# Triangular inverse: levels one to four on 32x32 diagonal blocks at four corners of the array instead of 64x64 blocks at two

## What was changed

In levels one to four each 64x64 matmul is replaced by two 32x32 matmuls on its diagonal blocks, so a head takes four of them, one on each of the four diagonal 32x32 corners of the array, for each of the three products. The fifth level keeps two 64x64 matmuls a head. Since only the diagonal blocks of the banks are written now while the copies read whole banks, six banks are cleared first: four by VectorE (memset), two by ScalarE (a copy scaled by zero). The first product and the first update wait for the cleared banks.

```diff
--- before.py
+++ after.py
@@ -1387,6 +1387,8 @@
         ks_done, r_ready, u_done, u_ready, s_done, s_ready, o_done = (sem(n) for n in (
             "ks_done", "r_ready", "u_done", "u_ready", "s_done", "s_ready", "o_done"))
         state_in, cleared = sem("state_in"), sem("inv_cleared")
+        banks_clear, banks_clear0 = k.sig["crossed"].sem, k.sig["crossed"].take(4)
+        p_clear, p_clear0 = k.sig["grown"].sem, k.sig["grown"].take(2)
         sig = k.sig
         squared, squared0 = sig["squared"].sem, sig["squared"].take(5)
         gated, gated0 = sig["added"].sem, sig["added"].take(5)
@@ -1452,6 +1454,12 @@
         def item(n, u):
             return 3 * (n - 1) + u
 
+        def corners(n):
+
+            if n == LEVELS:
+                return [(rs, slice(0, HALF)) for rs in both]
+            return [(slice(32 * r, 32 * r + 32), slice(32 * (r % 2), 32 * (r % 2) + 32)) for r in range(4)]
+
         def p_bank(j):
             return b[1 + j % 2]
 
@@ -1545,13 +1553,13 @@
                     pe.wait_ge(xy_ready, j - 2)
                 else:
                     pe.wait_ge(x0_ready, 3)
-                    pe.wait_ge(v_ready, 3)
+                    pe.wait_ge(p_clear, p_clear0 + 2)
                 if j >= 2:
                     pe.wait_ge(w_ready, j - 1)
                 bank = by64(p_bank(j))
                 for h in range(heads_of[u]):
-                    for rs in both:
-                        last = pe.matmul(bank[rs, h, :], lt[u][rs, h, :], x[u][rs, h, :], start=True, stop=True)
+                    for rs, cs in corners(n):
+                        last = pe.matmul(bank[rs, h, cs], lt[u][rs, h, cs], x[u][rs, h, cs], start=True, stop=True)
                 last.then_inc(p_done, 1)
 
             def update(j):
@@ -1562,13 +1570,14 @@
                 else:
                     pe.wait_ge(k_ready, 3)
                     pe.wait_ge(at_done, 3)
+                    pe.wait_ge(banks_clear, banks_clear0 + 4)
                 bx, by = (by64(t) for t in xy_banks(j))
                 for h in range(heads_of[u]):
-                    for rs in both:
-                        pe.matmul(bx[rs, h, :], y[u][rs, h, :], w[u][rs, h, :], start=True, stop=True)
+                    for rs, cs in corners(n):
+                        pe.matmul(bx[rs, h, cs], y[u][rs, h, cs], w[u][rs, h, cs], start=True, stop=True)
                 for h in range(heads_of[u]):
-                    for rs in both:
-                        last = pe.matmul(by[rs, h, :], w[u][rs, h, :], y[u][rs, h, :], start=True, stop=True)
+                    for rs, cs in corners(n):
+                        last = pe.matmul(by[rs, h, cs], w[u][rs, h, cs], y[u][rs, h, cs], start=True, stop=True)
                 last.then_inc(xy_done, 1)
 
             def off(c):
@@ -1798,6 +1807,8 @@
                 keys(u)
             dve.wait_ge(gcol_exp, 1)
             run(dve.tensor_scalar(gcol[:], gcol[:], -1.0, None, ALU.mult))
+            for bank in (b[3], b[4], b[5], b[6]):
+                dve.memset(bank[:], 0.0).then_inc(banks_clear, 1)
             k.ada_dve(dve, 8)
             for j, (n, u) in enumerate(steps):
                 dve.wait_ge(p_done, j + 1)
@@ -1929,6 +1940,9 @@
             exps(2)
             first(1)
             values(2)
+            act.wait_ge(v_ready, 3)
+            for bank in (b[1], b[2]):
+                act.activation(by128(bank), k.ident[:].unsqueeze(1).to_broadcast([P, 4, P]), ACT.Copy, scale=0.0).then_inc(p_clear, 1)
             first(2)
             k.ada_act(act, 8)
             for j, (n, u) in enumerate(steps):
```

## The program it belongs to

```python
kb = k * beta[..., None]
lower = jnp.where(strict, jnp.einsum('bhncd,bhnsd->bhncs', kb, k) * jnp.exp(jnp.where(strict, diff, 0.0)), 0.0)
m = lower + jnp.eye(C, dtype=jnp.float32)          # C = 64
u = lax.linalg.triangular_solve(m, v * beta[..., None], left_side=True, lower=True, unit_diagonal=True)
w = lax.linalg.triangular_solve(m, kb * jnp.exp(gc)[..., None], left_side=True, lower=True, unit_diagonal=True)
```

## Where the time went without the edit

| | us |
|---|---|
| median of 3 runs (lowest to highest) | 1640.88 (1639.87 to 1643.61) |
| the profiled execution's own time | 1642.35 |
| its span in the trace | 1640.5 |
| TensorE busy (share of the span) | 1564.6 (95%) |
| weight loads of TensorE | 1322.8 (81%) |
| VectorE | 1147.0 (70%) |
| ScalarE | 960.0 (59%) |
| stretch 221.60 to 279.00, the 15 steps: TensorE, VectorE, ScalarE busy | 55.20, 10.35, 16.28 of 57.40 |
| the same stretch: granted clock, DMA share, GB/s | 0.97, 0.72, 244 |

### One profiled run, no edit

One profiled execution on the slowest core, in us unless ns is written; L12 is line 12 of the kernel. 1 busy time (PEld: TensorE's weight loads), 2 busy tenths in 40 slices (PEclk: granted clock), 3 DMA queues, 4 the chain that ended last, 5 costly groups with the idle time before them and its releaser, 6 DMA issues.

```text
span 1640.5 us, 25574 instructions
## 1 busy us (share of the span) xinstructions
PE 1564.6 (95%) x10437; PEld 1322.8 (81%) x10437; DVE 1147.0 (70%) x1264; ACT 960.0 (59%) x1176; POOL 106.7 (7%) x193
## 2 busy tenths in 40 slices
PE   6999889989999998999889999999999999999997
PEld 4898467869999987996867888888888888888885
DVE  4785631685444545437678888888888888888887
ACT  3564323555334435327757777777777777777775
POOL 2220100000000000000021010100001010000021
PEclk9999999999999999999999999999999999999999
DMA  9820986479553467369339999999999999999995
GB/s 344 236 78 33 353 290 211 151 231 239 154 148 108 156 206 257 105 216 362 103 126 368 364 370 377 363 385 360 378 372 367 386 357 385 361 373 362 370 380 189
DMA packets 268971, 450.05 MB, mean 274 GB/s; under 512 B 12793, under 2 KB 125818, under 8 KB 268846
## 3 DMA queue, kind: packets, MB, share of 16 engines
q1 hardware_dynamic: 264312, 433.72, 76.5%
q0 software_dynamic: 3632, 13.11, 2.0%
q10 hardware_dynamic: 902, 1.50, 0.3%
HBM read 423.78 MB, written 24.51 MB: 273 GB/s over the span
## 4 chain that ended last, share of the span: by engine, by line
PE 46%; DVE 2%; DMA 1%; ACT 1%; issue 0%; SPq 0%; DVEq 0%; ACTq 0%
PE bank L469 14%; PE bank L471 14%; PE bank L470 14%; PE bank L2886 1%; DMA slot_rows<-gate_rows_far 1%; DVE w_lo_late L3126 1%; PE bank L2860 1%; PE bank L2870 0%; PE bank L2808 0%; ACT w_hi_late L2974 0%; DVE raw L3265 0%; PE bank L2801 0%; DVE raw L3259 0%; DVE xT L3254 0%; PE bank L2945 0%
## 5 line engine op out<-in xcount | busy, mean ns | idle before, releaser
L3126 DVE TENSOR_TENSOR w_lo_late<-raw,w_hi_late 128x2048 fp32r<-128x2048 f32 x262 | 598.5, 2290 | 102.1 <-ACT w_hi_late L2974 100.7
L2974 ACT ACTIVATE w_hi_late<-raw 128x2048 fp32r<-128x2048 f32 x262 | 502.6, 1918 | 156.9 <-PE bank L471 156.9
L469 PE MATMUL bank<-w_hi_late,hg_hi 128*128 128x512 f32 (+1 forms) x768 | 292.4, 381 | 1.7 <-ACT hg_hi L2991 0.9
L471 PE MATMUL bank<-w_hi_late,hg_lo 128*128 128x512 f32 (+1 forms) x768 | 289.4, 377 | 0.0
L470 PE MATMUL bank<-w_lo_late,hg_hi 128*128 128x512 f32 (+1 forms) x768 | 289.4, 377 | 0.0
L340 DVE TENSOR_TENSOR w_lo_main<-raw,w_hi_main 128x2048 fp32r<-128x2048 f32 (+1 forms) x50 | 112.4, 2248 | 89.4 <-ACT w_hi_main L332 89.4
L469 PEld LDWEIGHTS bank<-w_hi_late,hg_hi 128*128 128x128 f32 x768 | 144.6, 188 | 30.8 <-DVE w_lo_late L3126 1.2
L471 PEld LDWEIGHTS bank<-w_hi_late,hg_lo 128*128 128x128 f32 x768 | 144.6, 188 | 29.3
L470 PEld LDWEIGHTS bank<-w_lo_late,hg_hi 128*128 128x128 f32 x768 | 144.7, 188 | 28.0
L469 PE MATMUL bank<-w_hi_late,act_hi 128*128 128x512 f32 x352 | 142.1, 404 | 0.5 <-DVE w_lo_late L3126 0.3
L471 PE MATMUL bank<-w_hi_late,act_lo 128*128 128x512 f32 x352 | 139.6, 397 | 0.0
(11 more groups left out here) (563 smaller groups left out, 2777.7 us busy)
## 6 DMA issues: line engine op xcount, KB each, us to landing
raw<-in_moe_w_gate SPq DMA_DIRECT2D x88, 1024.0 KB, 7.3
raw<-in_moe_w_up SPq DMA_DIRECT2D x88, 1024.0 KB, 7.3
raw<-in_moe_w_down SPq DMA_DIRECT2D x88, 1024.0 KB, 6.1
ada_delta<-in_ada_w SPq DMA_DIRECT2D x32, 1024.0 KB, 7.8
raw<-in_gdn_w_in SPq DMA_DIRECT2D x16, 1024.0 KB, 9.7
raw<-in_ada_w SPq DMA_DIRECT2D x12, 1024.0 KB, 7.0
slot_rows_far<-zero_row SPq DMA_DIRECT2D x1, 12288.0 KB, 37.8
raw<-in_ffn_w_gate SPq DMA_DIRECT2D x22, 512.0 KB, 4.6
```

Source lines behind the costliest of these rows:

```text
L469: pe.matmul(out, w_hi, x_hi, start=start, stop=False)
L471: return pe.matmul(out, w_lo, x_hi, start=False, stop=stop)
L2974: act.activation(k.w_hi[:, m % SPL, :], k.raw[:, k.slot(m), :], ACT.Copy).then_inc(k.hi_ready, 1)
L3126: dve.tensor_tensor(k.w_lo[:, m % SPL, :], k.raw[:, k.slot(m), :], k.w_hi[:, m % SPL, :], ALU.subtract).then_inc(k.raw_split, 1)
```

## Timing with the edit

The kernel now needs 1.6% more time.

The changed kernel takes 1666.22 us (1665.41 to 1669.54) beside 1640.38 us (1639.87 to 1643.61) for the kernel before in the same comparison: a ratio of 1.0162, with a 95% interval from 1.0149 to 1.0176. It is slower by 25.8 us, and outside the range of the prediction. The profiled execution took 1666.89 us, its span is 1665.2 us.

What follows compares the result with a forecast made beforehand. The prediction took TensorE to bound the 15 loop steps; 240 products of a head saving 46 ns each give 11 us, less 1 us for instruction stalls, for 1631 us, range 1625 to 1643 us.

Steps and rivals of the forecast that it cites:

- a gain of 11 us in the array: Levels one to four of the loop: 240 products of a head, each 46 ns shorter, save 11 us.
- instruction stalls: In the loop: twice as many instructions must be fetched while the weight tiles load, priced at 1 us.
- TensorE bounds the loop: The 15 loop steps: TensorE is busy for nearly all of their 57.4 us; ScalarE and VectorE wait for it.
- the loop's length passes to the end: After the loop: everything there waits for it, so the gain of 11 us passes to the end.
- four corners overlap: Products in levels one to four: two rounds of four records, so a head costs about 70 instead of 116 ns.
- the clearing is hidden: Before the loop: ScalarE idles 2.74 us and VectorE 6.21 us, against about 1.2 and 2.4 us of new work.
- the tile loads delay the instructions: In the loop: instructions must be fetched while weight tiles load, part of the 1 us taken off for stalls.
- The contrary case: Loop records leave no faster than 29 ns: a head costs 232 ns, loop grows 28 us, 1668 us; slower had chance 0.18.

## Afterwards

### Why the prediction was wrong

The prediction forecast 1631 us, a gain of 11 us in the array less 1 us for instruction stalls. The kernel took 1666.22 us, 25.8 us more than before.

The main cause is TensorE's instruction supply. The change doubles the matmuls of levels one to four, 480 more, and their instructions are brought in by DMA in 16 KB blocks of about 64 float32 matmuls each: the loop needs 18 of them instead of 10. In the changed loop they start 4.31 us apart while the array is through with such a block of 32x32 products in about 1.3 us (128 records at 10 ns). TensorE stands in eleven waits, 26.4 us together, in the midst of groups of matmuls without a semaphore, and each ends 2.3 to 2.9 us after a block started. With the 64x64 matmuls merely cut in two, so with the count doubled but with no 32x32 corners and no cleared banks, the kernel was slower in the same way: a ratio of 1.0146 (1.0129 to 1.0163), a loop of 77.23 us beside 78.87 with the change and 54.33 before, and its first wait behind the same record. The kernel before has a wait of 1.45 us at that record too.

Step by step:

- That TensorE bounds the loop was right as far as it went: 52.13 us busy of 54.33. What the rows did not say is how near a second limit lay. Ten blocks in 54.33 us are one in 5.4 us, and two waits inside groups of the kernel before, 1.45 and 0.92 us, were that limit showing. They were in the trace, and the prediction has nothing on them. That the loop's length passes to the end was right as well: 24.54 us of the loop are 24.7 us of the span.
- That four corners overlap, at some 70 ns for a head, was right: at full clock a product of 64 records took 0.58 us to the start of the next group, 73 ns for the 8 records of a head, where it had been 116. As time the gain never showed: TensorE was busy for 55.98 us of the loop instead of 52.13, with the clock at 0.74 instead of 0.97, and the waits came on top. A burst of two products ran 128 records in 1.24 us. The Trainium skill, page "TensorE: Matmul & The Clock Gate", section "Part 3: Packing small matmuls — row/col tiling", has matmuls on different 32x32 tiles start about 4 ns apart and run side by side; the trace agrees with the overlap, and what one record with its weight load took here was 10 ns.
- That the clearing is hidden was right. ScalarE's 1.12 us and VectorE's 2.11 us of it ended ahead of the loop, which began at 220.90 us, not later than before.
- That instruction stalls cost 1 us is the step that failed: the waits for blocks took 26.4 us, where the kernel before had 2.4. The right thing was named and priced at 1 us, with no count of what was to be brought in and how fast. Counted, it is plain: 18 blocks in the 43 us that the forecast left for the loop (54.33 less 11) would be one every 2.4 us. With the DMA engines nearly idle they came 3.67 us apart, and beside the tile loads 4.31 us. 18 blocks at 4.31 us are 78 us, and the loop took 78.87 (a rough match, since the last blocks of the loop were not waited for).
- That the tile loads delay the instructions was right, but it is the smaller part. With the tile loads cut to an eighth of their bytes in both kernels, the loop was 50.17 us without the change and 67.12 with it: 16.95 us are lost with no heavy loads beside the blocks, and 7.6 of the 24.54 us come with the loads (the changed kernel with light loads is one execution).
- The contrary case gave 1668 us, by records that leave no faster than 29 ns. Its time is near by luck, and its mechanism is not what happened: where instructions were there, records left at 10 ns; only the mean, waits and all, is 34 ns (4.31 us over 128).

The lower clock, 0.74 in the loop instead of 0.97, is not the main cause. In the loop it first fell to 0.50 inside a wait of 4.43 us. With the matmuls cut in two the clock was 0.91, and that loop was only 1.6 us shorter; its matmuls are larger, so what the clock itself cost is not shown.

The Trainium skill, page "Runtime: NRT & Kernel Launch", section "Instruction fetch mechanics", describes the refill in blocks of 16 KB and calls the cost of crossing from one to the next mostly hidden. The trace agrees with the block, 0.29 MB in 18 packets, and contradicts the second: up to 4.6 us stood open at one crossing. By that page's rule the forecast of about 1631 us would have stood.

Half of the work on four corners, which is the number of matmuls of the kernel before, did not make the kernel faster: a ratio of 1.0005 (0.9994 to 1.0017), with TensorE busy for 39.16 us of the loop instead of 52.13. Six waits, 14.2 us together, that each end 2.3 to 2.6 us after a block started, took the place of the array's time. This run alone could not tell supply from corners, since waits and a clock of 0.75 stayed in it, and its ten blocks came 5.2 us apart for a reason that no run shows.

Not settled: when the next block is asked for. With light loads the next transfer starts 1.0 to 1.3 us after such a wait has ended, which fits a request made only when the block just arrived is taken up; no run varies that. Beside the full tile loads it starts 1.0 to 2.6 us after, while the time from the start of a transfer to the end of the wait stays about the same (2.3 to 2.7 us with light loads, 2.3 to 2.9 with full ones). So the loads seem to delay the start of a block and not its way to the engine.

### What to carry to other kernels

Before small matmuls are made smaller, count the instructions: a change that doubles the matmuls and halves their columns can only pay while a block of 64 float32 matmuls lasts TensorE longer than the next block takes to come, 3.7 to 4.3 us here. Look in the trace for a wait for "issue" in the middle of a group of equal matmuls, and at the packets of the instruction queue in that stretch; two short waits of this kind in the kernel before, 1.45 and 0.92 us, were the sign here that the limit was near. Fewer and larger matmuls were worth more than better overlap here, and heavy loads beside the dense stretch of small matmuls made the instructions later still (7.6 us).

### What the runs showed of the hardware that was not expected

- TensorE's instructions come in blocks of 16 KB, 64 float32 matmuls (128 records of matmuls and as many of weight loads); a wait for one ended 2.3 to 2.9 us after its transfer started, though the transfers in the changed loop are themselves recorded with 0.9 to 1.4 us (in the kernel before one took 1.8).
- Starved of them, TensorE got a block every 3.67 us with light loads (3.35 to 3.95), and every 4.31 us beside 1 MB tile loads, where single waits reached 4.6 us.
- Where it gets them, four 32x32 float32 matmuls on the four diagonal corners overlap to 10 ns a record, against 29 ns for two 64x64 corners.
